# A two-layer hybrid mixer and ConvFFN trunk on eight cores: statistics banks, gated products, input scaling, down pieces and weight casts rearranged

## The edit

- The sums of squares of the branches C and A use the banks SF and SM; C no longer takes a place in the ring of six.
- VectorE does the gated products of token blocks 2 and 3 ahead of the pre-norm of the next tile, and the scaling of branch C behind it.
- ScalarE scales the first four of eight input chunks (`pre_scale`), except in each layer's first tile.
- In the first tile of layer 1 the next tile's squares and its statistic come after the gates, as they already did in layer 0; the residual addition of the last channel-mixer tile of each layer is done by VectorE in place of GpSimd, and for the very last one VectorE adds the pairs of squares as well.
- The first pooling sums of a layer come ahead of the pairs of squares on GpSimd.
- The early down pieces are cut into nine in place of four, and the second half of the pieces of outputs 2 and 3 goes ahead of the statistic of the next tile. The post-norm products and the squares of the residual go to every second `j`.
- Layer 0's cast jobs are spread over its tiles 1 to 7 as 1, 1, 2, 2, 4, 5, 4, in place of 3 for each of tiles 1 to 6 and 1 in tile 7.

```diff
@@ -35,18 +35,19 @@
 YFJ = 4
-YMJ = 12
-FPJ = 15
+YMJ = [12, 14, 16, 18]
+FPJ = [14, 16, 18, 20]
 XJ = 7
...
 KP = ((0, 8), (8, 16), (16, 22))
-EARLYJ = {11: (1, 0), 13: (0, 0), 18: (0, 1), 19: (1, 1)}
+EARLYJ = {11: (1, 0, 0, 8), 12: (0, 0, 0, 3), 13: (0, 0, 3, 6), 14: (0, 0, 6, 8), 15: (0, 1, 8, 11), 16: (0, 1, 11, 14),
+          17: (0, 1, 14, 16), 18: (1, 1, 8, 12), 19: (1, 1, 12, 16)}
 WSEQ = []
...
     WSEQ.append(("up", _j))
-    if _j in (11, 18):
+    if _j in (11, 15):
         WSEQ.append(("dn", 0, EARLYJ[_j][1]))
...
@@ -59,7 +60,7 @@
 def sums(kind, i):
-    return 4 if kind in ("post", "fpre") and i % NT == 0 else SUMS[kind]
+    return 4 if kind in ("post", "fpre") and i % NT == 0 or (kind, i) == ("fpost", L * NT - 1) else SUMS[kind]
 
...
@@ -85,13 +86,19 @@
 ST = {s: n for n, s in enumerate(STATS)}
-SN = [sum(k != "C" for k, _ in STATS[:n]) for n in range(len(STATS))]
 PAIR0, SUM0, SUM_OF_PAIR, STAT_OF_SUM = {}, {}, [], []
...
     STAT_OF_SUM += [ST[_s]] * sums(*_s)
+
+
+def scaled(i, c):
+    l, t = divmod(i, NT)
+    if t > 0 and c < 4:
+        return "act", 4 * (i - l - 1) + c + 1
+    return "dve", 4 * (i + l) + c + 1
 
...
@@ -155,6 +157,7 @@
 JPT = -(-len(JOBS) // NT)
+FIRST = [0, 0, 1, 2, 4, 6, 10, 15, len(JOBS)]
 
...
@@ -385,13 +389,14 @@
 
+    def stat_bank(kind):
+        return SF if kind in ("C", "fpost") else SM
+
     def stat_done(n):
-        kind, i = STATS[n]
-        return ready(("st", i)) if kind == "C" else (p_st, SN[n] + 1)
+        return p_st, n + 1
 
     def stat_read(n):
-        kind, i = STATS[n]
-        return freed(("st", i)) if kind == "C" else (a_ln, SN[n] + 1)
+        return a_ln, n + 1
 
...
@@ -438,20 +443,17 @@
                 n = ST[(kind, i)]
-                if kind == "C":
-                    out = bank(("st", i))
-                else:
-                    out = (SF if kind in ("A", "fpost") else SM)[:]
-                    same = [s for s in range(n) if STATS[s][0] != "C" and (STATS[s][0] in ("A", "fpost")) == (kind in ("A", "fpost"))]
-                    if same:
-                        pe.wait_ge(*stat_read(same[-1]))
+                out = stat_bank(kind)[:]
+                same = [s for s in range(n) if stat_bank(STATS[s][0]) is stat_bank(kind)]
+                if same:
+                    pe.wait_ge(*stat_read(same[-1]))
                 if kind == "fpost" and i < (L - 1) * NT:
...
                     mm = pe.matmul(out, lhsT=onesb[:], rhs=BT[:, b, :] if nb == 4 else BS[:, (b0 + b) % 3, :], start=b == 0, stop=b == nb - 1)
-                mm.then_inc(p_ring if kind == "C" else p_st, 1)
+                mm.then_inc(p_st, 1)
 
...
@@ -484,7 +486,8 @@
                         if tb == 0:
-                            pe.wait_ge(v_ht, 8 * i + kc + 1)
+                            eng, n = scaled(i, kc)
+                            pe.wait_ge(a_ht if eng == "act" else v_ht, n)
                         mm = pe.matmul(out[:, 0:384], lhsT=HT[:, kc, tb * 128:(tb + 1) * 128], rhs=WV[:, kc, :], start=kc == 0, stop=kc == 7)
...
@@ -502,7 +505,7 @@
                         mm.then_inc(p_ring, 1)
-                    if tb == (3 if i == 0 else 1) and t < NT - 1:
+                    if tb == (3 if t == 0 else 1) and t < NT - 1:
                         stat("pre", i + 1)
...
@@ -640,13 +643,13 @@
                     if j in EARLYJ:
-                        m, p = EARLYJ[j]
-                        if p == 0:
+                        m, p, k0, k1 = EARLYJ[j]
+                        if k0 == 0:
                             if more:
...
                                 pe.wait_ge(a_yf, 8 * (i - 1) + 7 + m)
-                        piece(i, m, p)
+                        piece(i, m, p, k0, k1)
                     if more and j == POSTJ:
...
@@ -659,12 +662,12 @@
                     piece(i, m, 0)
+                for m in (2, 3):
+                    piece(i, m, 1)
                 if more:
...
                     stat("pre", i + 1)
-                for m in (2, 3):
-                    piece(i, m, 1)
                 for m in (0, 1):
...
@@ -727,6 +725,16 @@
                 square_pair("pre", i, q, X[:, b, 2 * q:2 * q + 2, :])
+
+            def pre_scale(i):
+                l, t = divmod(i, NT)
+                b = x_load(1, l, t)[0]
+                act.wait_ge(v_xr, 2 * i + 1)
+                if i >= 2:
+                    act.wait_ge(*ready(("u", i - 2, 2)))
+                for c in range(4):
+                    act.activation(out=HTM[:, i % 2, c, :], in_=X[:, b, c, :], func=AF.Identity, scale=DV[:, l, c:c + 1],
+                                   bias=MOD[:, l, c:c + 1]).then_inc(a_ht, 1)
 
...
@@ -761,9 +769,6 @@
                     rstd("fpost", i - 1)
-                    if more:
-                        for q in range(4):
-                            pre_square(i + 1, q)
                 act.wait_ge(g_halo, i + 1)
...
@@ -793,17 +798,22 @@
                         act.activation(out=VST[:, 4, :], in_=VST[:, 4, :], func=AF.Exp, scale=-0.5).then_inc(a_var, 1)
-                        if more and i > 0:
+                        if more and t > 0:
                             rstd("pre", i + 1)
...
                             rstd("A", i - 1)
-                if i == 0:
-                    rstd("pre", 1)
+                if t == 0:
+                    if l > 0:
+                        for q in range(4):
+                            pre_square(i + 1, q)
+                    rstd("pre", i + 1)
                 act.wait_ge(v_vs, 2 * i + 2)
...
                     act.activation(out=UU[:, c, :], in_=out_bank(("u", i, c)), func=AF.Gelu).then_inc(fb[RING[("u", i, c)][0]], 1)
+                if more:
+                    pre_scale(i + 1)
                 if i == 0:
...
@@ -907,11 +917,11 @@
                         rstd("post", i + 1)
-                    if FPJ <= j < FPJ + 4:
+                    if j in FPJ:
                         if more:
-                            fpre_square(i + 1, j - FPJ)
+                            fpre_square(i + 1, FPJ.index(j))
                         elif l + 1 < L:
-                            pre_square(i + 1, j - FPJ)
+                            pre_square(i + 1, FPJ.index(j))
                 if more:
...
@@ -1010,7 +1020,7 @@
                     v.wait_ge(*ready(("u", i - 2, 2)))
-                for c in range(8):
+                for c in range(4 if t > 0 else 0, 8):
                     v.wait_ge(v_xr, 2 * i + 1 + c // 4)
...
@@ -1086,6 +1096,11 @@
 
+            def add_f(i, m):
+                b = x_load(2, i // NT, i % NT)[0]
+                v.wait_ge(v_yf, 4 * i + m + 1)
+                v.tensor_tensor(out=YF[:, 2 * m:2 * m + 2, :], in0=X[:, b, 2 * m:2 * m + 2, :], in1=YF[:, 2 * m:2 * m + 2, :], op=ALU.add).then_inc(x_out, 1)
+
             def post_m(i, m):
...
@@ -1098,6 +1113,7 @@
                         post_f(i - 1, m)
+                        add_f(i - 1, m)
                 v.wait_ge(*freed(("v", i, 3)))
...
@@ -1117,20 +1133,22 @@
                 v.tensor_tensor(out=VNh, in0=VVh, in1=VST[:, 5, :].unsqueeze(2).broadcast_to([128, 24, 64]), op=ALU.add).then_inc(v_vn, 1)
-                if t < NT - 1 and i > 0:
-                    pre_norm(i + 1, 0)
                 gated(l, i, 2)
                 gated(l, i, 3)
+                if 0 < t < NT - 1:
+                    pre_norm(i + 1, 0)
                 if i == 0:
...
                     sgu_bias()
-                    pre_norm(1, 0)
-                if t > 0:
-                    branch_scale(l, i - 1, "C")
+                if t == 0:
+                    pre_norm(i + 1, 0)
                 if t == 0:
...
                     pre_norm(i + 1, 1)
+                if t > 0:
+                    branch_scale(l, i - 1, "C")
+                if t < NT - 1:
                     pre_scale(i + 1)
...
@@ -1305,8 +1323,8 @@
                         post_f(i - 1, j - YFJ)
-                    if more and YMJ <= j < YMJ + 4:
-                        post_m(i + 1, j - YMJ)
+                    if more and j in YMJ:
+                        post_m(i + 1, YMJ.index(j))
                     if l + 1 < L and j < NJ:
...
@@ -1314,6 +1332,9 @@
                                                 op=ALU.add).then_inc(v_mq, 1)
+                if i == L * NT - 1:
+                    for q in range(4):
+                        add_pair("fpost", i, q)
                 if l + 1 < L and not more:
...
@@ -1462,13 +1484,14 @@
             def cast_jobs(l, t, part, parts):
-                for job in JOBS[JPT * t:JPT * t + JPT][part::parts]:
+                jobs = JOBS[JPT * t:JPT * t + JPT] if l > 0 else JOBS[FIRST[t]:FIRST[t + 1]]
+                for job in jobs[part::parts]:
                     cast_job(l, job)
...
                 g.wait_ge(v_yf, 4 * i + m + 1)
-                g.tensor_tensor(out=YF[:, 2 * m:2 * m + 2, :], in0=X[:, b, 2 * m:2 * m + 2, :], in1=YF[:, 2 * m:2 * m + 2, :], op=ALU.add).then_inc(g_fx, 1)
```

(67 more changed lines are left out.)

## The computation

```python
def reference(x, c, ...):                      # DEPTH = 2, SEQ = 4096, D_MODEL = 1024, D_FF = 2816
    sc = jax.nn.silu(c)
    for l in range(DEPTH):
        sh1, sc1, g1, sh2, sc2, g2 = split(sc @ mod_w[l] + mod_b[l], 6)
        h = rms_norm(x, mix_pre_g[l]) * (1.0 + sc1) + sh1
        z_a, z_b, z_c = split(h @ w_in[l], [768, 1536])
        y_a = spatial_gating(gelu(z_a), ...)   # 6 heads x 64, chunks of 128: u * (W_causal @ layer_norm(v) + b)
        y_b = conformer_conv(z_b, ...)         # a * sigmoid(g), causal depthwise conv of 31, layer_norm, silu
        y_c = multiscale_pool(z_c, ...)        # trailing means over 2, 4, 8, 16 minus the token, a map per group
        y = concatenate([rms_norm(y_a, ga), rms_norm(y_b, gb), rms_norm(y_c, gc)])
        x = x + g1 * rms_norm(y @ w_out[l], mix_post_g[l])
        h = rms_norm(x, ffn_pre_g[l]) * (1.0 + sc2) + sh2
        ug, uv = split(causal_depthwise_conv(h @ ffn_up[l], 3 taps), 2)
        x = x + g2 * rms_norm((gelu(ug) * uv) @ ffn_down[l], ffn_post_g[l])
    return x
```

## Where the time went without the edit

| | |
|---|---|
| timed runs, us | 3216.14, 3339.9, 3523.09 (median 3339.9) |
| profiled execution, us | 3214.01 |
| span of the slowest core (7), us | 3212.5; the cores 3184.5 to 3212.5 |
| TensorE busy | 2744.9 us, 85% |
| VectorE busy | 2189.6 us, 68% |
| ScalarE busy | 1877.0 us, 58% |
| GpSimd busy | 1495.9 us, 47% |
| mean granted TensorE clock, core 7 | 0.934 of full speed |

### Profiler output for the unedited kernel

One profiled execution on the slowest core, in us unless ns is written; L12 is line 12 of the kernel. 1 busy time (PEld: TensorE's weight loads), 2 busy tenths in 40 slices (PEclk: granted clock), 3 DMA queues, 4 the chain that ended last, 5 costly groups with the idle time before them and its releaser, 6 DMA issues.

```text
span 3212.5 us, 52724 instructions; the slowest of 8 cores (3184.5 to 3212.5 us)
## 1 busy us (share of the span) xinstructions
PE 2744.9 (85%) x14852; PEld 1319.2 (41%) x14852; DVE 2189.6 (68%) x3701; ACT 1877.0 (58%) x2845; POOL 1495.9 (47%) x1025
## 2 busy tenths in 40 slices
PE   3746874999999999999976888589999999999996
PEld 1423362444444444444433445334444444444432
DVE  2846845768677686866757886376868677687673
ACT  2534624675757667576535663367675766767652
POOL 2523521447465564755544552024546455464543
PEclk9979966999999999999998997689999999999998
DMA  9789465578696776856933214724545455454542
GB/s 184 135 142 151 104 144 173 135 185 216 173 226 187 209 182 194 215 168 188 237 95 124 74 43 107 217 82 153 182 155 176 162 176 177 159 182 147 172 156 100
DMA packets 170484, 512.80 MB, mean 160 GB/s; under 512 B 17680, under 2 KB 55440, under 8 KB 167696
## 3 DMA queue, kind: packets, MB, share of 16 engines
q1 hardware_dynamic: 149120, 437.81, 42.7%
q0 software_dynamic: 21088, 71.62, 15.8%
HBM read 524.36 MB, written 91.37 MB: 192 GB/s over the span
## 4 chain that ended last, share of the span: by engine, by line
PE 56%; DVE 12%; ACT 10%; issue 8%; DMA 6%; SPq 3%; POOL 3%; another core or an unknown queue 2%; DVEq 0%; ACTq 0%; POOLq 0%
PE P L628 28%; PE P L604 10%; PE P L580 6%; PE P L503 4%; DVE R L1299 2%; DMA R<-down_b 2%; ACT R L874 2%; DVE R L1093 2%; DMA R<-taps_b 1%; DVE X L1003 1%; PE P L488 1%; DMA X<-x_fm 1%; DVE R L1065 1%; PE P L515 1%
## 5 line engine op out<-in xcount | busy, mean ns | idle before, releaser
L628 PE MATMUL P<-R 128*128 128x512 bf16 x5632 | 1279.7, 382 | 87.8 <-DVE R L1302 57.8
L628 PEld LDWEIGHTS P<-R 128*128 128x128 bf16 x5632 | 544.8, 98 | 770.1 <-issue 144.3
L890 ACT ACTIVATE R<-P,PV 128x510 f32<-128x510 f32 x704 | 541.0, 775 | 522.3 <-PE P L628 483.3
L1553 POOL TENSOR_TENSOR R<-R 128x512 bf16<-128x512 f32 x352 | 452.9, 1287 | 693.5 <-ACT R L895 683.2
L604 PE MATMUL P<-R 128*128 128x512 bf16 x2816 | 623.7, 379 | 6.9 <-DMA R<-down_b 6.9
L1302 DVE SCALAR_TENSOR_TENSOR R<-P,PV,R 128x510 f32<-128x510 f32 x704 | 526.6, 748 | 75.4 <-DVE R L1299 2.7
L1299 DVE SCALAR_TENSOR_TENSOR R<-P,PV,R 128x511 f32<-128x511 f32 x704 | 527.7, 750 | 50.3 <-DVE R L1294 1.1
L1419 POOL TENSOR_TENSOR SQ<-SQ 128x1024 f32<-128x1024 f32 x120 | 298.2, 2485 | 513.3 <-ACT SQ L923 283.0
L604 PEld LDWEIGHTS P<-R 128*128 128x128 bf16 x2816 | 274.6, 98 | 338.7 <-issue 10.5
L1294 DVE SCALAR_TENSOR_TENSOR R<-P,PV,CORR 128x2 f32<-128x2 f32 x704 | 148.9, 211 | 285.8 <-ACT R L890 284.9
L580 PE MATMUL P<-R 128*128 128x512 bf16 x1024 | 243.4, 383 | 1.7 <-ACT R L820 1.7
(11 more groups left out here) (155 smaller groups left out, 3048.5 us busy)
## 6 DMA issues: line engine op xcount, KB each, us to landing
R<-up_b SPq DMA_DIRECT2D x352, 512.0 KB, 4.1
R<-down_b SPq DMA_DIRECT2D x128, 512.0 KB, 5.0
X<-x_fm SPq DMA_DIRECT2D x64, 512.0 KB, 14.1
X<-xs_s SPq DMA_DIRECT2D x64, 512.0 KB, 5.6
R<-down_b SPq DMA_DIRECT2D x64, 384.0 KB, 4.1
up_b<-up_c POOLq DMA_DIRECT2D x22, 1024.0 KB, 15.0
xs_s<-R SPq DMA_DIRECT2D x32, 512.0 KB, 11.0
out_fm<-R SPq DMA_DIRECT2D x32, 512.0 KB, 6.8
```

The lines of the kernel that those rows point to most:

```text
L628: mm = pe.matmul(P[:, 2 * (j % 2) + g, :], lhsT=WU[s][:, kc, g * 128:(g + 1) * 128], rhs=HTF[:, kc, :], start=kc == 0, stop=kc == 7)
L890: act.activation(out=ACC[:, n % 3, g, 2:T], in_=P[:, 2 * (j % 2) + g, 2:T], func=AF.Identity, scale=PV[:, l, PV_FW + 88 + jj:PV_FW + 89 + ...
L1553: g.tensor_tensor(out=AT[:, j - 1, :], in0=ACC[:, k % 3, 0, :], in1=ACC[:, k % 3, 1, :], op=ALU.mult).then_inc(g_at, 1)
```

## Expected

TensorE was taken as busy for 85% of 3214 us, so only its waits could be won. 45 + 8 + 23 + 30 + 10 + 3 - 15 = 104 gave about 3110, set to 3120 us for overlap, range 3075 to 3175.

## Timing with the edit

Change in run time: +3.5%.

The changed kernel took 3327.14 us in its profiled execution and 3329.64 us in the next; the kernel before 3214.1 and 3216.14 us. The ratio is 1.0352, with a 95% interval of 1.0308 to 1.0397, so it is slower.

A forecast was written before the change was run, and what follows sets the result against it.

The forecast's parts named there:

- the finer down pieces: Channel mixer: finer pieces and spread post-norm products fill TensorE's waits for VectorE's convolution (57.8 us in 61 pieces): 30 us gain.
- the spread of the post-norm products: Channel mixer: together with finer pieces, fills TensorE's waits where no down piece stands between two up groups: 30 us jointly.
- The terms for the mixer: Mixer: 45 us for layer 0's input tiles landing in time, 8 us for queued sums, 23 us for steady tiles.
- The fewer early casts: Layer 0's mixer: one cast in each of the first two tiles, two in the next two; tile lands in time: 45 us.
- 8 us behind them: Layer 0's mixer: sums that queued behind the wait for the input tile come sooner: 8 us gain.
- The price of bunched casts: Layer 0: 13 of 19 casts in the last three tiles, ahead of tap loads and output weights: 15 us loss.
- The steady mixer tile: Mixer, VectorE nearly always busy: half the input scaling to ScalarE saves 1.9 us in each of 12 tiles: 23 us.
- The layer change: Between layers: squares no longer hold ScalarE and TensorE before the gates, VectorE adds the residual without hand-over: 10 us gain.
- The end: End of the kernel: 3 us gain.
- The forecast's own doubt: Bunched casts starve taps, output and first feed-forward weights over 120 us; time near 3240 us; slower by over 2%: 0.03.

## Looking back

### Why the prediction was wrong

The change was forecast to take 94 us off 3214 us; it added 113 us in the profiled executions (3327.14 against 3214.01).

**The main cause: a weight tile that holds its slot too long.** The forecast took the finer down pieces as filler that removes TensorE's waits for VectorE between up groups, 30 us of gain. That cut needs the second early weight tile three groups sooner. The forecast left out that a piece needs its weights when it starts and that they hold their slot until the last piece that uses them. Five slots serve all feed-forward weights in a fixed order. With the second early down tile loaded behind up group 15 in place of 18 and still used up at group 19, the load of group 20 can't go out before. SyncE's queue stood 17.4 us for this one slot, and TensorE then waited 3.58 us for weights in a layer 1 tile, and 4.9, 5.6 and 6.3 us at three places of a layer 0 tile, where casts of the next layer's weights share the DMA engines. With the four coarse pieces and their load places put back alone, the kernel took 3202.15 us in place of 3327.14. With the coarse pieces and only the load place left early, it took 3326.29 us. So the load place costs about 120 us (124 between these two; 105 to 124 over the seven executions of the former), and the cut of the pieces makes no difference to the total. Of the 30 us the waits show 19: with the channel mixer's order otherwise as before, the fine pieces took the waits for VectorE from 56.3 to 37.1 us.

**A second cause of about 54 us: the next tile's statistic comes later.** The forecast had no term for the down pieces of outputs 2 and 3 that move ahead of that statistic, and took the spread of the post-norm products as a gain alone. But ScalarE's chain to the next tile's first eviction takes 29 us from that statistic on, and TensorE needs its end. The 16 matmuls put it 3.45 us later. Its wait at up group 2 went from about 0.55 to 3.90 us (3.56 in one, 4.03 in another) in 12 of the 16 tiles. With the residual's schedule and the statistic put back together and the fine pieces kept, the longest wait for VectorE was 1.8 us and the ratio fell from 1.0352 to 1.0183. The two were not tried apart: in the changed kernel the sum of squares that the statistic reads was done 1.6 us after the statistic's old place, so the schedule alone would have delayed it too.

**Stalls cost more than their length.** In a layer 1 tile of the changed kernel the granted clock was 1.00 from 2549 to 2560 us, 0.81 in the 9 us after the stall of 3.58 us, and 1.00 again from 2573:

```profile
2564.00:2573.00 9.00, 8.98 (x34) 3.75 (x35) 3.72 (x8) 3.76 (x6) 3.17 (x2) 0.81 0.86 300
```

(The clock is the third figure from the end.) These are the two levels of 1.2 and 2.4 GHz within one stretch: the clock was 0.50 from 2565 to 2568 us and 1.00 from 2569 on. The 32 matmuls took 8.75 us in place of 7.07, 1.7 us on top of 3.6. A stall for VectorE did the same: after 3.90 us, 16 matmuls took 5.30 us in place of 3.62. Not every stall did: after one of 3.53 us in layer 1's first tile, 32 matmuls took 7.07 us. Over layer 0's channel mixer TensorE was busy for 1079.2 us in place of 1039.7 with the same 5154 matmuls, so some 40 of the 121 us lost there are slower matmuls and not waits. By the Trainium skill, "TensorE: Matmul & The Clock Gate", section "HAM oscillation — how this bites in real kernels", matmuls that wait for a DMA between bursts fall back to the lower clock; the trace agrees for the stall of 3.58 us. The forecast had no such term.

**The terms for the mixer held in part.** The fewer early casts were to give 45 us in layer 0, and 8 us behind them. TensorE's two long waits for a tile's first eviction, 44.5 us before, became one of 6.3 us. In the kernel with the channel mixer's order undone, putting the casts back alone moved the start of layer 0's convolution from 374.8 to 415.9 us, 41 us. The price of bunched casts was set at 15 us; the same comparison gives 20 us in the convolution, where waits for the taps went from 30.4 to 57.1 us over the span, and 7 us in layer 0's channel mixer. The net gain was 11 us of span (3172.9 to 3161.7), where the forecast had 38. By the Trainium skill, "DMA: Bandwidth & Descriptors", section "Issuing engines are not separate DMA queues", transfers issued by GpSimd and SyncE run on the same 16 engines and interleave. The traces agree: with three casts in a tile ScalarE's longest wait for an input tile of SyncE's was 41.4 us, and 13.5 to 15.5 us with one or two.

The steady mixer tile was to go from 36.0 to 34.1 us in 12 tiles, 23 us in all; in layer 1 it took 34.0, so that half came. In layer 0 little of it is seen: with the casts put back its mixer ended only 3.5 us earlier than before (415.9 against 419.4). The trace has a new wait there, 3.4 us in each of four tiles, of the modulation matmuls for ScalarE's eviction of the pooling branch, which now stands behind its half of the input scaling; that this is the whole of it was not tried. The layer change was to give 10 us and gave 10: from layer 1's first matmul to the second tile's is 54.5 us, and was 64.6. The end was to give 3 us. With the channel mixer's order undone, ScalarE's last eviction was followed by 16.6 us in place of 30.5, so 14 us: GpSimd's adds of 2.3 and 1.3 us and its four residual adds of 12.0 us in all, with the stores behind them, gave way to adds of VectorE.

**The forecast's own doubt pointed to the wrong place.** The way to slower that it named was starved taps and first weights after the bunched casts; it gave slower by over 2% 3 chances in 100. The bunched casts cost 27 us and not the 120 us of that doubt. What made the kernel slower was starvation for want of a slot: in the changed kernel's channel mixer the DMA engines were less busy than before (0.64 against 0.72 in layer 0).

With both costs gone and the rest of the change kept, the kernel took 3163.3 to 3164.7 us, 0.9824 of the kernel before (0.9793 to 0.9854). That lies in the range of 3075 to 3175 us forecast for the whole, but not by the forecast's sum: this kernel lacks the term of 30 us, the other terms add up to 74 us, and it gained 51.

### What to carry to other kernels

When work is cut finer or moved earlier, list what it holds and until when: a weight tile in a ring of few slots is paid from its load to its last use, and the load that stands behind it in the queue is where the stall shows, several groups later. To find it, look for a gap in the issuing queue's timeline and for its own longest wait, not at the line that stalls.

Moving matmuls past a statistic is free for TensorE only if nothing that TensorE needs later hangs on that statistic; follow the chain on the other engines to where it comes back.

### What the runs showed that was not expected

- A stall of 3.58 us on TensorE was followed by 9 us at a granted clock of 0.81, which added 1.7 us, and one of 3.53 us was not; over layer 0's channel mixer the granted clock was 0.95 in the changed kernel and 0.99 before.
- The load place of a single 512 KB weight tile, three up groups early, made the kernel slower by about 120 us: 87 us of it in layer 0's channel mixer (1201.6 against 1114.4 us), and 30 us in six tiles of layer 1 (855.9 against 825.8 us).
- Three casts for each mixer tile kept an input tile of 2 MB waiting so long that ScalarE stood 39.9 us for it; with one or two casts in each of tiles 1 to 4 the longest such wait was 13.5 us.
